# Gated recurrence stage: a quarter of a projection block moved from behind to ahead of the wait for the last masked scores

**Trace summary.** How to read it: one execution, slowest core, us unless ns; L and a number is a source line. 1 busy time by engine, 2 the same in 40 slices (tenths; PEclk the granted TensorE clock), 3 DMA queues, 4 the chain that set the end, 5 groups by cost and what they waited for, 6 DMA issues and landing times. The chain is left out here.

```text
span 6499.7 us, 108182 instructions
## 1 busy us (share of the span) xinstructions
PE 6195.5 (95%) x42728; PEld 5814.5 (89%) x42728; DVE 3583.4 (55%) x6657; ACT 2017.3 (31%) x3082; POOL 0.7 (0%) x6
## 2 busy tenths in 40 slices
PE   8999988999999999999989999889999999999999
PEld 6787768989999989999967877689899999899999
DVE  3444353357788875555434443533577888755554
ACT  2223223232234442222222232232322344422222
POOL 0000000000000000000000000000000000000000
PEclk9999989999999999999999999899999999999999
DMA  3222112234446665454322122122333466655443
GB/s 105 68 51 78 59 50 74 82 116 116 118 135 182 189 194 205 179 177 170 133 98 71 49 76 65 44 78 77 121 116 116 138 180 188 201 196 184 170 175 135
DMA packets 494795, 805.68 MB, mean 124 GB/s; under 512 B 81716, under 2 KB 303156, under 8 KB 476212
## 3 DMA queue, kind: packets, MB, share of 16 engines
q1 hardware_dynamic: 494436, 800.67, 38.7%
HBM read 616.20 MB, written 186.72 MB: 124 GB/s over the span
## 5 line engine op out<-in xcount | busy, mean ns | idle before, releaser
L1665 PE MATMUL ps<-parts,splits 128*128 128x288 f32 x13632 | 1850.0, 296 | 0.0
L1665 PEld LDWEIGHTS ps<-parts,splits 128*128 128x128 f32 x13632 | 1812.9, 188 | 2.5
L2146 PE MATMUL ps<-parts,vh 128*128 128x320 f32 (+1 forms) x4096 | 885.0, 298 | 37.0 <-DVE splits L2217 30.9
L2146 PE MATMUL ps<-splits,vh 128*128 128x320 f32 (+1 forms) x4096 | 874.0, 295 | 0.0
L2146 PE MATMUL ps<-parts,vl 128*128 128x320 f32 (+1 forms) x4096 | 873.5, 295 | 0.0
L2222 DVE TENSOR_TENSOR vl<-third,vh 128x512 fp32r<-128x512 f32 x512 | 353.6, 691 | 669.2 <-ACT vh L2165 669.0
L2165 ACT CAST vh<-third 128x512 fp32r<-128x512 f32 x512 | 317.9, 622 | 1155.8 <-PE ps L2146 1121.5
L2146 PEld LDWEIGHTS ps<-parts,vh 128*128 128x128 f32 x4096 | 626.8, 189 | 50.0 <-issue 31.4
L2146 PEld LDWEIGHTS ps<-splits,vh 128*128 128x128 f32 x4096 | 627.8, 189 | 0.0
L2146 PEld LDWEIGHTS ps<-parts,vl 128*128 128x128 f32 x4096 | 627.4, 188 | 0.0
L163 PE MATMUL ps<-xn,wr 128*128 128x288 f32 x1952 | 498.3, 409 | 24.5 <-DVE wk L690 11.7
(11 more groups left out here) (378 smaller groups left out, 7701.0 us busy)
## 6 DMA issues: line engine op xcount, KB each, us to landing
raw<-in_u SPq DMA_DIRECT2D x256, 512.0 KB, 4.2
third<-in_v SPq DMA_DIRECT2D x512, 256.0 KB, 2.6
activated<-go SPq DMA_DIRECT2D x256, 288.0 KB, 4.5
coefficients<-wt SPq DMA_DIRECT2D x34, 2048.0 KB, 9.3
wr<-in_w_cm SPq DMA_DIRECT2D x104, 512.0 KB, 4.3
first<-activated SPq DMA_DIRECT2D x32, 1152.0 KB, 5.8
raw<-activated SPq DMA_DIRECT2D x32, 1152.0 KB, 5.7
wb<-coefficients SPq DMA_DIRECT2D x32, 1152.0 KB, 8.4
```

Of the source, the lines that this page charges most:

```text
L1665: last = nc.tensor.matmul(out, wp[:, slot, k, :], xp[:, k, cols], start=(k == 0 and wp is T.wh and xp is T.xh), stop=(k == KD - 1 and wp i ...
L2146: last = nc.tensor.matmul(out, vp[:, x % 4, m * P:(m + 1) * P], gp[:, row, col:col + size], start=begins, stop=False, skip_group_check=True)
```

**Starting point.**

| what | value |
|---|---|
| median of 3 runs | 6496.63 us (6491.1 to 6502.9) |
| the profiled execution's own time | 6501.4 us |
| its span in the profile | 6499.7 us |
| TensorE matmul busy | 6195.5 us (95%) |
| VectorE busy | 3583.4 us (55%) |
| ScalarE busy | 2017.3 us (31%) |
| granted TensorE clock, mean | 0.973 of full speed |
| granted TensorE clock, 4082 to 4098 us (last stage of this kind) | 1.00 |
| projections ahead, L163, all stages | 498.3 us busy, x1952 records |

**Reference program.**

```python
def gla_chunked(q, k, v, log_f, s0):
    def step(s, inp):
        qi, ki, vi, fi = inp
        cum = jnp.cumsum(fi, axis=2)
        rel = cum[:, :, :, None, :] - cum[:, :, None, :, :]
        rel = jnp.exp(jnp.where(incl[:, :, None], rel, -jnp.inf))
        scores = jnp.einsum('bhik,bhjk,bhijk->bhij', qi, ki, rel)
        o = jnp.einsum('bhij,bhjv->bhiv', scores, vi) + jnp.einsum('bhik,bhkv->bhiv', qi * jnp.exp(cum), s)
        last = cum[:, :, -1:, :]
        s_new = jnp.exp(last[:, :, 0, :, None]) * s + jnp.einsum('bhjk,bhjv->bhkv', ki * jnp.exp(last - cum), vi)
        return s_new, o
    ...
...
o, s_hgrn_new = gla_chunked(heads(h_q) * HEAD_K ** -0.5, k_in, heads(h_i), log_f, s_hgrn)
o_hgrn = head_rms_norm(o, hgrn_norm) * jax.nn.silu(heads(h_g).astype(f32))
```

**Patch.** In the stage of the gated recurrence, the third pair of matmuls of block 5 (k = 4 and 5) stood behind the wait for all five masked tiles, ahead of the products for the states. It is issued ahead of that wait now, directly behind the second pair (k = 2 and 3). The last pair (k = 6 and 7) keeps its place behind the state products. Nothing else is changed.

```diff
@@ -604,9 +604,8 @@
             for t in range(TILES):
                 last = nc.tensor.transpose(tile(bank(T, 6, NP_), t), tile(ke[LEVELS if t < 4 else 3], t), T.ident)
             last.then_inc(s["turned"], 1)
-            pe_ahead(nc, pe, T, s, GDN_SLOTS, 5, 5, 2, 2, 2)
+            pe_ahead(nc, pe, T, s, GDN_SLOTS, 5, 5, 2, 2, 4)
             pe.wait_ge(s["masked_"], TILES)
-            pe_ahead(nc, pe, T, s, GDN_SLOTS, 5, 5, 2, 4, 2)
             pe_state_products(nc, pe, T, s, vt)
             pe_ahead(nc, pe, T, s, GDN_SLOTS, 5, 5, 2, 6, 2)
             pe.wait_ge(s["taken"], 6)
```

**Forecast.** The prediction took TensorE to bound the kernel and the moved pair to fill its wait: 8 x 1.0 = 8 us off 6496.6 gives 6488.6 us, range 6481 to 6498 us.

**Effect.**

| | kernel before | changed kernel |
|---|---|---|
| median, us | 6496.63 (6491.1 to 6502.9, 9 runs) | 6476.56 (6473.77 to 6485.67, 9 runs) |
| profiled execution, us | 6501.4 | 6485.3 |
| its span, us, and mean granted TensorE clock | 6499.7, 0.973 | 6483.6, 0.974 |

A forecast was written before the change was run, and what follows sets the result against it.

The forecast's parts named there:

- The stage's own gain: At TensorE's wait for the last mask, the moved pair saves 0.83 to 1.07 us per stage, likeliest 8 us in all.
- The weight load that the prediction feared: At the head of the state products, about 0.2 us of weight load, hidden until now, might show: 0.83 us saved.
- One step beside it: Behind the state products, VectorE, idle 1.15 us until they came, can take them 1.07 us sooner.
- The rival on the slow side: Bank 5 matmuls delay VectorE's last mask, or stage-end loss: about 2 us a stage, 6513 us; chance 0.03 (slower by over 0.2%).
- The step that failed: Over the whole kernel, the eight stages' gain goes through to the barrier: 6496.6 - 8 = 6488.6 us.

**Why the prediction was wrong in size.**

**The stage's own gain was right.** The forecast was that a pair of matmuls of at most 1.14 us fits into the 1.46 us that TensorE waited for the last mask, that 0.3 to 0.4 us of waiting would be left, and that 0.83 to 1.07 us a stage of the gated recurrence, 8 us in all, would be saved. Measured: 0.51 us of waiting left, 0.97 us saved from mask to outputs in the stage read line by line, a stage of 50.75 instead of 51.7 us in each of the eight. That is 7.8 us. The weight load that the prediction feared at the head of the state products, at about 0.2 us, did show, at 0.11 us. One step beside it was off without a cost: VectorE was to take the state products 1.07 us sooner and took them 0.62 us sooner, but the outputs didn't wait for it.

**The rival on the slow side didn't come.** A longer run of matmuls might have held up VectorE's last mask; it takes 0.69 us before and after, and no stage became longer.

**The step that failed is that this was the whole sum.** The prediction took 8 us from 6496.6 and left every later stage at its old length; the range, 6481 to 6498 us, allowed only for the spread of runs. It priced the clock at nothing and gave no reason, although the page before showed a mean granted clock of 0.973, not 1.00. The changed kernel measured 6476.56 us, and in a second comparison 6479.45 us. By means, 17 runs of it took 6479.5 us and 52 of the kernel before 6496.8 us: 17.3 us, give or take 2 (95%, from the spread of the runs, here and below).

**The main cause of the measured outcome has two parts: 7.8 us from the filled wait, and some 9.5 us more (17.3 - 7.8) from less time at TensorE's lower clock in stages that the diff doesn't touch.** The mean granted clock rose from 0.9730 to 0.9751. As the two levels are 1.2 and 2.4 GHz, the share of time at the lower is 2 x (1 - clock): 351 us before, 323 us after. Those 28 us are worth up to 14 us where TensorE is what is waited for, so they cover the missing 9.5. That the clock makes the surplus is borne out by the runs, without any trace. Over 124 runs of the changed kernel, the kernel before and four variants, the time falls within each kernel by 4.7 us for every 0.001 of mean clock, and 2.1 times that is 9.9 us. At equal clock the changed kernel is 7.6 us faster than the kernel before, give or take 1.6: the stages' own gain and nothing else. In the traces of the two kernels the later savings lie where the clock differs: in the next stage (gated DeltaNet), where the first 60 us hold a dip in seven of eight cases before and in four and two of eight in the two profiles of the changed kernel (a whole stage with one took 100.04 us, one without 99.13 us), and at the end of attention, where six stretches of 40 us had a mean clock of 0.843 before and 0.870 after.

The Trainium skill, "TensorE: Matmul & The Clock Gate", Part 1, says that the clock gate's window runs free, isn't restarted by a kernel, and that the same kernel therefore meets the change of clock at different points from run to run. On the last point the traces agree: of two profiles of the same changed kernel, the first DeltaNet stage has a mean clock of 0.97 in one and 1.00 in the other.

**Why the clock rose isn't settled: neither the shorter stage nor the filled wait brings it alone.** With the wait filled but two useless matmuls put back behind it, so that the stage was as long as before, the kernel took 6494.95 us, at a mean clock of 0.9735. By means it saves 2.7 us, give or take 4 (11 runs, 6494.1 us). Seven of eight DeltaNet stages dipped, as before; the end of attention had 0.870, as in the changed kernel. With the pair left out and the wait whole, so that the stage was as short as after, it took 6485.11 and 6484.34 us in two comparisons, at a mean clock of 0.9739. By means that is 10.1 us saved, give or take 4 (22 runs, 6486.7 us), of which 7.8 are the shorter stages themselves; three and two of eight stages dipped. With one useless pair added to the kernel before, 7.8 us of work cost 2.9 us of time, as the mean clock went up from 0.9733 to 0.9740. So longer stages went with a higher clock as well as shorter ones: it isn't a gain that is proportional to anything in the diff, and nothing in the trace of before gave its size.

**What stays open.** The changed kernel lies 7.2 us, give or take 4, below the one with the pair left out, though their stages are equally long. That difference is the clock's too: at the same recorded clock of 0.974, four runs of the changed kernel average 6484.9 us and six of the other 6485.3 us, against 6493.5 us for eight of the kernel before. Held against the kernel before that ran beside it, the clock rose by 0.0008 with the wait filled and the length kept, by 0.0009 and 0.0008 with the length shortened and the wait kept, and by 0.0016 with both. It would fit these numbers that each has a share of about half, but a single rise is uncertain by some 0.0006, so the runs don't show it. How a length or an idleness of a microsecond comes to move the clock of later stages, and which place in them decides it, stays open too, as each kernel has one or two profiles.

**What to carry to other kernels.**

Where work is laid into a wait, price the stage by its rows, and that price will hold; then look at the mean granted clock of the whole. If it is below 1.00 and single stretches in later stages dip and others of the same kind don't, any change of timing upstream, shorter or longer, can move the total, here by some 10 us: widen the range by that, and compare the clock means before an effect is ascribed to the edit. In every variant tried here the clock went up, so a fall wasn't seen; nothing in the rows rules one out. Two checks are cheap: compare runs of both kernels at equal clock, which gave the edit's own 7.6 us here, and put the same amount of useless work back in the same place, which took the saving back to 2.7 us.

**What was not expected of the hardware.**

Eight times 0.97 us more work on TensorE (a stage of 52.7 instead of 51.7 us) made the kernel only 2.9 us slower, ratio 1.0005, 0.9996 to 1.0014. Eight times 0.97 us less made it 20.1 us faster by the medians of the first comparison and 16.3 us in the second. Execution times of one kernel followed the granted clock from run to run: the changed kernel's two fastest runs, 6473.77 and 6474.0 us, had a mean clock of 0.976 and 0.977, its two slowest, 6485.3 and 6485.67 us, 0.974. Over all kernels a step of 0.001 in the mean clock went with 4.7 us. Such a step is 2 x 0.001 x 6500 = 13 us of time at the lower level, of which at most half, 6.5 us, can be lost.
